# Rotary queries of two attention heads worked together on 128 partitions

### Which function is being tuned?

```python
a = h @ w_dqkv                                   # (768, 704)
c_q, c_kv, k_pe = jnp.split(a, [384, 640], axis=-1)
q = (rms_norm(c_q, g_q) @ w_uq).reshape(B, 768, 8, 128 + 64)
kv = (rms_norm(c_kv, g_kv) @ w_ukv).reshape(B, 768, 8, 128 + 128)
q_nope, q_pe = jnp.split(q, [128], axis=-1)
k_nope, v = jnp.split(kv, [128], axis=-1)
q_pe = apply_rope(q_pe, cos[:, None, :], sin[:, None, :])   # pairwise rotation
k_pe = apply_rope(k_pe, cos, sin)
s = (q_nope . k_nope + q_pe . k_pe) * (128 + 64) ** -0.5    # per head
p = softmax(s);  o = p @ v                       # latent rows over 768 keys, context rows over 256
```

### What was edited?

The rotary columns of the query weights are laid behind the plain ones, two heads side by side. On even heads, two heads' rotary queries are projected onto 128 partitions, copied and rotated in one go; on odd heads nothing of this is done, and the scores read partitions 64 to 127. The rotation matrix becomes two blocks on the diagonal of a 128x128 tile that VectorE first clears; the rotary key and the cosine and sine tables stand on both partition halves. The semaphore totals are adapted.

```diff
-        rot = sb("rot", [ROPE, ROPE])
+        rot = sb("rot", [P, P])
...
-        KPT = work(9984, N_ALL)[0:ROPE, :]
-        KPR = work(10752, N_ALL)[0:ROPE, :]
+        KPT = work(9984, N_ALL)
+        KPR = work(10752, N_ALL)
...
-        CA = work(13568, AW)
+        CA = work(13568, AW + ROPE)
...
-        qpT = work(13056, N_ALL)[0:ROPE, :]
-        qpR = work(13824, N_ALL)[0:ROPE, :]
-        cosT = work(14592, N_ALL)[0:ROPE, :]
-        sinT = work(15360, N_ALL)[0:ROPE, :]
+        qpT = work(13056, N_ALL)
+        qpR = work(13824, N_ALL)
+        cosT = work(14592, N_ALL)
+        sinT = work(15360, N_ALL)
...
         @block.sync
         def _(sp):
-            for name, dst in (("ident", ident[:, :]), ("rot", rot[:, :]), ("cst", cst[:, :]), ("cs", cs[:, :, :]),
+            sp.wait_ge(S("rot_zero"), 1)
+            for h in range(2):
+                sp.dma_start(rot[h * ROPE:(h + 1) * ROPE, h * ROPE:(h + 1) * ROPE], I["rot"]).then_inc(S("rot_in"), 16)
+            for name, dst in (("ident", ident[:, :]), ("cst", cst[:, :]), ("cs", cs[:, :, :]),
                               ("gcol", gcol[:, :])):
...
-            sp.dma_start(w_uq, I["w_uq"].rearrange("(p j) n -> p j n", j=QC)).then_inc(S("w_uq_in"), 16)
+            wq = I["w_uq"].rearrange("(p j) (h x) -> p j h x", j=QC, x=NOPE + ROPE)
+            for j in range(QC):
+                sp.dma_start(w_uq[:, j, 0:HEADS * NOPE].rearrange("p (h x) -> p h x", h=HEADS), wq[:, j, :, 0:NOPE]).then_inc(S("w_uq_in"), 16)
+                sp.dma_start(w_uq[:, j, HEADS * NOPE:].rearrange("p (h x) -> p h x", h=HEADS), wq[:, j, :, NOPE:]).then_inc(S("w_uq_in"), 16)
             sp.dma_start(w_o, I["w_o"].rearrange("(h p) n -> p h n", p=P)).then_inc(S("w_o_in"), 16)
 
-            sp.dma_start(cosT, I["cosT"]).then_inc(S("rope_in"), 16)
-            sp.dma_start(sinT, I["sinT"]).then_inc(S("rope_in"), 16)
+            for h in range(2):
+                sp.dma_start(cosT[h * ROPE:(h + 1) * ROPE], I["cosT"]).then_inc(S("rope_in"), 16)
+                sp.dma_start(sinT[h * ROPE:(h + 1) * ROPE], I["sinT"]).then_inc(S("rope_in"), 16)
...
-                    nc.tensor.transpose(ct[0:ROPE, (QC + KC) * P:(QC + KC + 1) * P], CA[:, QL + KVL:AW], ident[:, :])\
+                    nc.tensor.transpose(ct[:, (QC + KC) * P:(QC + KC + 1) * P], CA[:, QL + KVL:AW + ROPE], ident[:, :])\
...
             for h in range(HEADS):
                 if h:
                     pe.wait_ge(S("p_ready"), AT * h)
                     pe.wait_ge(S("pt_ready"), AT * h)
-                    pe.wait_ge(S("q_rope"), h)
-                project(bank2(4), w_uq, h * (NOPE + ROPE) + NOPE, ROPE, CQT, QC, S("qp_mm"))
-                project(bank2(2), w_ukv, h * (NOPE + VD), NOPE, CKT, KC, S("kn_mm"))
-                pe.wait_ge(S("qp_ready"), h + 1)
+                    pe.wait_ge(S("q_rope"), (h + 1) // 2)
+                if h % 2 == 0:
+                    project(bank2(4), w_uq[:, :, HEADS * NOPE + h * ROPE:HEADS * NOPE + (h + 2) * ROPE], CQT, QC, S("qp_mm"))
+                project(bank2(2), ukv[:, :, h, 0:NOPE], CKT, KC, S("kn_mm"))
+                pe.wait_ge(S("qp_ready"), h // 2 + 1)
...
-                rotate(bank2(6)[0:ROPE], qpT, S("q_rot"))
-                project(bank2(0), w_uq, h * (NOPE + ROPE), NOPE, CQT, QC, S("qn_mm"))
+                if h % 2 == 0:
+                    rotate(bank2(6), qpT, S("q_rot"))
+                project(bank2(0), w_uq[:, :, h * NOPE:(h + 1) * NOPE], CQT, QC, S("qn_mm"))
                 pe.wait_ge(S("qn_ready"), h + 1)
                 pe.wait_ge(S("kn_ready"), h + 1)
-                pe.wait_ge(S("q_rope"), h + 1)
+                pe.wait_ge(S("q_rope"), h // 2 + 1)
+                half = slice(h % 2 * ROPE, (h % 2 + 1) * ROPE)
...
-                                mm = nc.tensor.matmul(dst[:, lo:hi], qpR[:, q0:q0 + P], KPR[:, lo:hi], start=False, stop=True)
+                                mm = nc.tensor.matmul(dst[:, lo:hi], qpR[half, q0:q0 + P], KPR[half, lo:hi], start=False, stop=True)
...
             for h in range(HEADS):
-                act.wait_ge(S("qp_mm"), h + 1)
-                act.activation(qpT, bank2(4, N_ALL)[0:ROPE], ACT.Copy).then_inc(S("qp_ready"), 1)
+                if h % 2 == 0:
+                    act.wait_ge(S("qp_mm"), h // 2 + 1)
+                    act.activation(qpT, bank2(4, N_ALL), ACT.Copy).then_inc(S("qp_ready"), 1)
...
+            v.memset(rot[:, :], 0.0).then_inc(S("rot_zero"), 1)
...
-                    v.tensor_copy(CA[:, QL + KVL:AW], ps[:, QL + KVL:AW]).then_inc(S("ca_ready"), 1)
+                    v.tensor_copy(CA[:, QL + KVL:AW + ROPE].rearrange("p (k n) -> p k n", k=2),
+                                  ps[:, QL + KVL:AW].unsqueeze(1).to_broadcast((P, 2, ROPE))).then_inc(S("ca_ready"), 1)
...
-                v.wait_ge(S("q_rot"), h + 1)
-                if h:
-                    v.wait_ge(S("s_mm"), h * AT)
-                rope(qpR, qpT, bank2(6, N_ALL)[0:ROPE], S("q_rope"))
+                if h % 2 == 0:
+                    v.wait_ge(S("q_rot"), h // 2 + 1)
+                    if h:
+                        v.wait_ge(S("s_mm"), h * AT)
+                    rope(qpR, qpT, bank2(6, N_ALL), S("q_rope"))
```

More of the change, by code:

```diff
@@ L239, in build @@
                 ("s_rows", "rows_a", 64), ("s_h_out0", "ada_in0", 64), ("s_h_out1", "ada_in1", 64), ("s_x_out", "x_in", 16 * AT),
-                ("s_hc_in", "w_dqkv_in", 16), ("s_par_in", "w_ukv_in", 16), ("s_b_in0", "w_uq_in", 16), ("s_b_in1", "w_o_in", 16),
-                ("s_c_in0", "ada_in2", 64), ("s_t_in", "ada_in3", 0), ("s_d_in", "rope_in", 32), ("s_wg_in0", "rows_m", 64),
-                ("s_wg_in1", "const_in", 80), ("s_bg_in", "modb_in", 32), ("s_rowg", "rows_g", 32), ("s_xr_in", "mod_out", 32),
+                ("s_hc_in", "w_dqkv_in", 16), ("s_par_in", "w_ukv_in", 16), ("s_b_in0", "w_uq_in", 96), ("s_b_in1", "w_o_in", 16),
+                ("s_c_in0", "ada_in2", 64), ("s_t_in", "ada_in3", 0), ("s_d_in", "rope_in", 64), ("s_wg_in0", "rows_m", 64),
+                ("s_wg_in1", "const_in", 64), ("s_bg_in", "modb_in", 32), ("s_rowg", "rows_g", 32), ("s_xr_in", "mod_out", 32),
                 ("s_rown", "tri_in", 32),
@@ L246, in build @@
                 ("s_tab_v", "ca_ready", AT), ("s_tab_a", "c_sd", AT), ("s_tab_ready", "k_rope", 1), ("s_w_ready", "qn_ready", HEADS),
-                ("s_w_tp", "qn_mm", HEADS), ("s_wt_ready", "qp_ready", HEADS), ("s_v_mm", "kn_mm", HEADS),
+                ("s_w_tp", "qn_mm", HEADS), ("s_wt_ready", "qp_ready", HEADS // 2), ("s_v_mm", "kn_mm", HEADS),
                 ("s_v_ready", "ot_lat", HEADS), ("s_fwd_done", "kn_ready", HEADS), ("s_bwd_done", "mod_free", 0),
-                ("s_cc_ready", "q_rope", HEADS), ("s_kk_mm", "qp_mm", HEADS), ("s_kk_ready", "ot_ctx", HEADS),
-                ("s_y_mm", "q_rot", HEADS), ("s_y_ready", "p_ready", HEADS * AT), ("s_hd", "mod_ready", 2),
+                ("s_cc_ready", "q_rope", HEADS // 2), ("s_kk_mm", "qp_mm", HEADS // 2), ("s_kk_ready", "ot_ctx", HEADS),
+                ("s_y_mm", "q_rot", HEADS // 2), ("s_y_ready", "p_ready", HEADS * AT), ("s_hd", "mod_ready", 2),
                 ("s_gelu", "p_exp", HEADS * AT), ("s_yt_tp", "p_tp", HEADS * AT), ("s_yt", "nmax", HEADS * AT),
@@ L779, in _ @@
             pe.wait_ge(S("cs_ready"), 1)
-            pe.wait_ge(S("const_in"), 5 * 16)
+            pe.wait_ge(S("const_in"), 4 * 16)
             for n in range(ADA_T):
@@ L837, in _, with project @@
             pe.wait_ge(S("v_ready_v"), AT)
-            rotate(bank2(6)[0:ROPE], KPT, S("k_rot"))
-            pe.wait_ge(S("w_uq_in"), 16)
-            def project(dst, w, col, m, src, n, done):
+            pe.wait_ge(S("rot_in"), 32)
+            rotate(bank2(6), KPT, S("k_rot"))
+            pe.wait_ge(S("w_uq_in"), 6 * 16)
+            def project(dst, w, src, n, done):
                 for lo, hi in ((0, 512), (512, N_ALL)):
                     for j in range(n):
-                        mm = nc.tensor.matmul(dst[0:m, lo:hi], w[:, j, col:col + m], src[:, j, lo:hi], start=j == 0, stop=j == n - 1)
+                        mm = nc.tensor.matmul(dst[:, lo:hi], w[:, j], src[:, j, lo:hi], start=j == 0, stop=j == n - 1)
                 mm.then_inc(done, 1)
+            ukv = w_ukv.rearrange("p j (h x) -> p j h x", x=NOPE + VD)
             for h in range(HEADS):
@@ L1063, in _ @@
             A = Steps(act, S("act_step"))
-            act.wait_ge(S("const_in"), 5 * 16)
+            act.wait_ge(S("const_in"), 4 * 16)
             act.activation(csl[:, :, :], cs[:, :, :], ACT.Silu).then_inc(S("cs_ready"), 1)
@@ L1519, in _ @@
             W = Steps(v, S("dve_step"))
-            v.wait_ge(S("const_in"), 5 * 16)
+            v.memset(rot[:, :], 0.0).then_inc(S("rot_zero"), 1)
+            v.wait_ge(S("const_in"), 4 * 16)
             v.wait_ge(S("tri_in"), 32)
@@ L1580, in _ @@
```

(6 more changed lines are left out.)

### What does the profiler show before the change?

One profiled execution on the slowest core, in us unless ns is written; L12 is line 12 of the kernel. 1 busy time (PEld: TensorE's weight loads), 2 busy tenths in 40 slices (PEclk: granted clock), 3 DMA queues, 4 the chain that ended last, 5 costly groups with the idle time before them and its releaser, 6 DMA issues.

```text
span 3739.9 us, 38753 instructions
## 1 busy us (share of the span) xinstructions
PE 2995.2 (80%) x9919; PEld 1501.4 (40%) x9920; DVE 1295.7 (35%) x3649; ACT 619.9 (17%) x1000; POOL 546.6 (15%) x452
## 2 busy tenths in 40 slices
PE   8789999888998888888977601787788888888885
PEld 1444444444444444444421501644344444444442
DVE  1333323323332223222334999713222222222222
ACT  1122222111111111111120600202111111111111
POOL 0000000011211111111211093000111111111111
PEclk9899999999999999999988855887899999999998
DMA  9300002467668887887668100342488888778775
GB/s 333 125 0 1 1 13 82 161 217 221 185 207 279 280 280 256 279 278 253 195 177 300 40 0 5 75 130 119 158 280 283 272 286 282 248 263 282 243 240 150
DMA packets 161323, 699.32 MB, mean 187 GB/s; under 512 B 16246, under 2 KB 37238, under 8 KB 110714
## 3 DMA queue, kind: packets, MB, share of 16 engines
q1 hardware_dynamic: 110160, 511.75, 36.1%
q0 software_dynamic: 51104, 186.80, 20.7%
HBM read 594.58 MB, written 99.71 MB: 186 GB/s over the span
## 4 chain that ended last, share of the span: by engine, by line
DMA 43%; PE 27%; DVE 17%; issue 8%; POOL 2%; ACT 1%; SPq 1%; POOLq 1%; DVEq 0%; ACTq 0%
DMA scratch_acc<-sb_work,sb_idxs 38%; PE ps L646 3%; PE ps L773 3%; DVE sb_work L1268 2%; PE ps L846 2%; PE ps L626 2%; PE ps L909 2%; PE ps L786 2%; PE ps L804 2%; PE ps L879 2%; PE ps L227 2%; DMA sb_work<-scratch_f,sb_idxg 1%; DMA sb_ring<-ada_w 1%; PE ps L878 1%; POOL sb_work L1644 1%
## 5 line engine op out<-in xcount | busy, mean ns | idle before, releaser
L646 PE MATMUL ps<-sb_ring,sb_work 128*128 x2432 | 1075.7, 595 | 18.5 <-issue 10.4
L646 PEld LDWEIGHTS ps<-sb_ring,sb_work 128*128 128x128 f32 x2432 | 460.7, 191 | 612.1 <-issue 611.5
L626 PE MATMUL ps<-sb_ring,sb_work 128*128 x1216 | 616.6, 654 | 5.4 <-issue 4.2
L227 PE MATMUL ps<-sb_ident,sb_work 128*128 128x128 f32 x1684 | 288.1, 325 | 323.6 <-DMA sb_work<-scratch_f,sb_idxg 269.3
L1644 POOL DMA_INDIRECT sb_work<-scratch_f,sb_idxg x156 | 152.3, 976 | 1764.8 <-DVE sb_work L1268 1339.2
L227 PEld LDWEIGHTS ps<-sb_ident,sb_work 128*128 128x128 f32 x1684 | 242.0, 202 | 346.0 <-DMA sb_work<-scratch_f,sb_idxg 278.7
L626 PEld LDWEIGHTS ps<-sb_ring,sb_work 128*128 128x128 f32 x1216 | 249.4, 217 | 270.4 <-issue 267.8
L1282 DVE TENSOR_TENSOR sb_work<-sb_work,ps 128x256 f32<-128x256 f32 x152 | 64.0, 421 | 598.6 <-ACT sb_work L981 598.6
L1649 POOL DMA_INDIRECT scratch_acc<-sb_work,sb_idxs x152 | 243.0, 1599 | 80.1 <-issue 45.9
L1251 DVE TENSOR_SCALAR sb_work<-sb_iota_b,sb_work 128x128 bf16<-128x128 bf16 x792 | 199.3, 332 | 80.0 <-issue 79.5
L983 ACT ACTIVATE sb_work<-ps 128x1024 f32<-128x1024 f32 x152 | 155.6, 1023 | 421.1 <-PE ps L227 421.1
(11 more groups left out here) (331 smaller groups left out, 2821.7 us busy)
## 6 DMA issues: line engine op xcount, KB each, us to landing
sb_ring<-w_gate SPq DMA_DIRECT2D x128, 1024.0 KB, 6.6
sb_ring<-w_up SPq DMA_DIRECT2D x128, 1024.0 KB, 11.1
sb_ring<-w_down SPq DMA_DIRECT2D x128, 1024.0 KB, 13.0
sb_ring<-ada_w SPq DMA_DIRECT2D x12, 2048.0 KB, 9.6
sb_ring<-ada_w POOLq DMA_DIRECT2D x12, 2048.0 KB, 14.4
sb_rows<-scratch_mod SPq DMA_DIRECT2D x18, 512.0 KB, 9.5
sb_ring<-w_glu SPq DMA_DIRECT2D x4, 2048.0 KB, 20.9
scratch_f<-sb_work SPq DMA_DIRECT2D x10, 512.0 KB, 2.6
```

The costliest lines, as they stand in the source:

```text
L227: ins = nc.tensor.transpose(dst[:, j * P:j * P + src.shape[0]], src[:, j::n], ident[0:src.shape[0], 0:src.shape[0]])
L626: mm = nc.tensor.matmul(PS[:, 4 + half, :], HHT[u][:, j, :], dn[:, j, half * 512:(half + 1) * 512], start=j == 0, stop=j == FC - 1)
L646: mm = nc.tensor.matmul(PS[:, 2 + u, :], XT[u][:, j, :], gu[:, :, j, :], start=j == 0, stop=j == DC - 1)
```

### What were the times without the change?

| | before |
|---|---|
| time, median of 3 (lowest to highest) | 3754.48 us (3748.79 to 3769.64) |
| span of the profiled execution | 3739.9 us |
| busy over the span: PE, DVE, ACT, POOL | 80%, 35%, 17%, 15% |
| attention heads (226 to 556 us): PE busy | 303.91 us of 330 |
| attention heads: DVE, ACT busy | 110.01 us, 90.48 us |
| attention heads: granted TensorE clock | 1.00 |
| load of the query weights: size, from issue to landing | 2304 KB, 13.8 us |

### What was expected?

TensorE was taken to pace the attention heads: -22.0 us from four odd heads, +0.6 for a transfer, +0.2 for the key copy, sum -21.2, so 3754.5 became 3733 us, range 3718 to 3747.

### Faster or slower?

Run time went down by 0.71%.

| | before | after |
|---|---|---|
| time, median (lowest to highest) | 3755.26 us (3748.79 to 3769.64, 4 runs) | 3727.53 us (3722.04 to 3732.02, 4 runs) |
| ratio of the times, 95% interval | | 0.9929 (0.9909 to 0.995) |
| span of the profiled execution | 3739.9 us | 3730.2 us |
| first matmul of the whole kernel | 14.65 us | 15.71 us |
| start of head 0's projections | 226.34 us | 227.47 us |

What follows compares the result with a forecast made beforehand.

Steps and rivals of the forecast that it cites:

- The forecast's saving in the heads, 22.0 us: Attention heads: four odd heads, each rid of 5.50 us, would take 22.0 us off TensorE's chain.
- A pair costs in the even head what one head cost: Even heads: TensorE streams the same 768 columns for 64 or 128 output rows, so two heads' rotary queries cost no extra.
- The odd head's 5.50 us: Odd heads: dropping twelve rotary query passes, 4.07 us, and two rotation matmuls, 1.43 us, saves 5.50 us each.
- The start: 0.6 us forecast: Kernel start: one more transfer issued ahead of the first conditioning weights adds about 0.6 us.
- The wider copy of the rotary key: Rotary key: copying it wider adds an estimated 0.1 to 0.3 us on the chain.
- The way to the other side: Before head 0: late query weights or rotary tables hold it about 43 us, giving 3776 us; slower by over 0.5%: 0.04.
- ScalarE's and VectorE's copies on 128 partitions: Rotary copies and rotation in the heads: counted as long on 128 partitions as on 64; dropped ones hide behind TensorE.

### Why the forecast came true, and which terms of it were too small

**The main cause** is that TensorE paces the attention heads and that every second head no longer projects and rotates a rotary query. The forecast said so and put the time at 3733 us, with a range of 3718 to 3747; it came to 3727.5. With this work left out of the odd heads of the old kernel, all else kept 64-wide, odd heads fell from 41.13 to 35.28 us and the attention stage from 329.6 to 306.2 us: 23.4 of the 26.1 us that the whole change takes from the stage. The rest are the even heads, which became 0.69 us shorter each.

That the time came within 6 us of the forecast says little by itself: four executions of the kernel before lie 21 us apart. The forecast's saving in the heads, 22.0 us, was 4.1 us too small.

**"A pair costs in the even head what one head cost": mis-sized.** The forecast let 64-wide and 128-wide passes cost the same and put nothing for switching between them, so that the even head would keep its time. It became cheaper, 40.44 against 41.13 us. With the 128-wide form in every head and nothing dropped, every head took 40.45 us, with the same number of passes. With the weights moved alone, heads stayed at 41.13 us. So it is the width, and of that not the narrow passes themselves (in the kernel before, passes of 512 columns follow each other 0.43 us apart at either width) but the change between narrow and wide ones: the twelve wide passes of the plain query took 4.08 us behind a 64-wide rotation and 3.88 behind a 128-wide one, the two long passes of the rotation 1.00 and 0.86 us, and the block with twelve rotary passes 6.79 and 6.45. Four changes in a head, from wide to narrow and back twice, cost 0.20 + 0.14 + 0.34 = 0.68 us.

The timeline shows what happens at such a change. Kernel before, the step from the key's projection to the rotation (PEld is the load of a weight, PE the passes):

```profile
274.18 0.19 PEld L833 LDWEIGHTS ps<-sb_work,sb_rot 64*64 64x64 f32 x2 [0.33 <-issue]
274.18 1.07 PE L833 MATMUL ps<-sb_work,sb_rot 64*64 64x512 f32 x2
```

The same step in the kernel after:

```profile
309.28 0.41 PEld L840 LDWEIGHTS ps<-sb_work,sb_rot 128*128 128x128 f32 x2
309.49 1.02 PE L840 MATMUL ps<-sb_work,sb_rot 128*128 128x512 f32 x2
```

With equal shapes the weight load runs 0.21 us ahead of its pass, under the passes before it. With a new shape it starts together with its pass and no longer ahead of it. A single load took 0.13 us for 64x64 weights and 0.19 for 128x128 in this trace, close to the 0.14 us of a change into the 64-wide rotation and the 0.20 us of a change into the 128-wide query. The Trainium skill, on its page "TensorEngine Tiling (Array Packing)", section Key Properties, states that changing the tiling mode drains TensorE. The trace agrees in that each change delays the passes behind it, here by 0.14 to 0.20 us; whether a drain or the load that did not run ahead makes the delay, no run here tells apart.

**The odd head's 5.50 us: mis-sized by the same term.** The forecast let the odd head save 5.50 us; it lost 5.84. The forecast took 4.07 us for the twelve rotary passes as 12/20 of a block that held two of the changes, and found the twelve wide passes at 4.08. That the two agreed was chance: each held some 0.20 us of a change. Without changes twelve passes take 3.88 us, and the four changes in the head go with the work: 3.88 + 0.86 + 0.43 + 0.68 = 5.85. Over four pairs the forgotten part is 4 x (0.34 + 0.69) = 4.1 us. With it the sum is 22.0 + 4.1 - 1.1 for the later start = 25.0 us, by which the attention's end moved, in place of the 21.2 forecast.

**The start: 0.6 us forecast, 0.96 measured at the issue.** The forecast counted one transfer more ahead of the first weights, but not that the first one now waits for the tile to be cleared: 0.29 us, from 0.73 to 1.02. The weights are issued at 5.95 us in place of 4.99, and the first matmul begins 1.06 us later. The wider copy of the rotary key, forecast at 0.1 to 0.3 us, took 0.21 us on the chain in place of 0.14. Head 0 began 1.13 us later, but what exceeds the 0.96 us can't be put down to the change: in the old kernel with only the odd heads' rotary work left out, nothing ahead of head 0 was changed, and yet its first matmul began 0.73 us and head 0 0.89 us later than in the trace of before.

**The way to the other side did not come.** The fear was that query weights in pieces of 512 and 256 bytes, or the rotary tables behind them, land too late for head 0. With this load alone in the old kernel the six transfers took medians of 9.4 and 6.7 us to land, and head 0 began at 226.37 against 226.34 us. In the changed kernel the last table was issued at 121.88 us and such tables took 14.4 us (median) to land, an estimated 90 us before head 0 began.

**ScalarE's and VectorE's copies on 128 partitions** took as long as on 64, as assumed: ScalarE's copy of the rotary query 0.81 us on 128 partitions and 0.80 on 64, VectorE's steps of the rotation 0.96 and 0.95.

**What stays open** is the rest of the end-to-end number. The stage gives 25.0 us, the medians 27.7 with an interval of 19 to 34, and the one profiled pair 9.7. From the attention's end to the end of the span, code that the change leaves alone took 3183.9 us before, 3199.2 after, 3192.8 with the wide form everywhere and 3183.6 with the layout alone, each with 152 scattered blocks. These 15.6 us hide more than half of the gain in a pair of profiles.

The traces show part of what varies. In that stretch the same 8439 recorded passes kept TensorE busy for 2506.1 us at a mean granted clock of 0.90 before, and for 2518.9 us at 0.89 after. Its first 96 passes took 41.44 us at 1.00 before, and 43.13 us at 0.96 with the wide form in every head. Both traces with 128-wide rotary queries are the longer and slower-clocked ones there, so two single traces don't exclude that the change itself slows what follows. Against it stand the four timed executions of the kernel after, whose mean clocks over the whole span were 0.904 (the profiled one), 0.908, 0.909 and 0.912, against 0.907 to 0.912 in seven of the kernel before, and the medians: were the stretch 15 us longer each time, they would differ by some 10 us and not by 19 to 34. What sets the clock there was not tried. The medians lie around the stage's 25 us, and nothing shows that the change reaches past its stage.

### What carries over to other kernels?

Where one engine paces a loop, price a change by the pieces of that engine's chain, and look at how neighbouring pieces meet: a narrow matmul between wide ones costs its passes and a stop on either side, so filling the array with two heads at once saves both. Before trusting one pair of profiles for a gain of half a per cent, compare how long the untouched stages took in each, and read the gain from the stage that was changed. A transfer put ahead of the first weights delays them by its issue, here with a wait 0.96 us; one that is needed 200 us later could stand behind them, which was not tried here.

### What did the hardware show unexpectedly?

Matmuls of another tile height pay as those of another width do. The chain of waits of the kernel after, two passes of 512 columns of the plain scores over 128 rows (L891), once behind rotary scores over 64 rows and once behind transposes over 128 rows, and between them two such passes of the rotary scores (L892):

```profile
278.70 1.05 PE ps L891 x2
279.76 1.05 PE ps L892 x2
...
282.87 0.86 PE ps L891 x2
```

The same work takes 1.05 us behind another height and 0.86 behind its own. The scores still change between 128 and 64 rows at each of their halves, and pay 0.19 us each time in these rows. Ordering the passes by shape, or filling the rotary part up to 128 rows, was not tried.
